# Latents of 24 of 64 decode cache tiles gathered channel-outermost instead of turned on TensorE

## The diff under test

Blocks 2, 4 and 6 (tiles 16 to 23, 32 to 39, 48 to 55) are also gathered from a copy of the cache that the host lays out channel-outermost, page by page: for every page one indirect gather of 128 rows of 1 KB, 8 for a block, into one of two buffers. ScalarE and VectorE read these tiles from SBUF in place of the turned ones in PSUM, and TensorE turns only the rotary keys there. The blocks themselves are still gathered as before, since the weighted sum of latents needs them. GpSimd issues the column gathers of block 2 before the gather of block 2, those of block 4 before the gather of block 4, and those of block 6 behind the gather of block 6; the gathers of blocks 5 and 6 now stand ahead of the work on `dT`. A table `page_of` and a column `row` are loaded, and one VectorE instruction makes the row numbers. The loads of the first two `xT` tiles wait for tile 55, as they share bytes with the buffers, and some tile numbers at which side work starts are moved.

```diff
@@ -70,6 +70,14 @@
 PER = CHUNK // P
+PAGES = CHUNK // PAGE
+SUBS = PAGE // PER
+BY_COLUMN = (2, 4, 6)
+column_slot = lambda c: BY_COLUMN.index(c) % 2
+by_column = lambda t: t // PER in BY_COLUMN
+turns = lambda t: sum(1 for u in range(t + 1) if not by_column(u) or u % BATCH == 0)
 CONSTS = 7
@@ -86,9 +94,9 @@
 LATE_AT = (3, 4)
-Q_SUMS_AT, NEW_AT, TOKENS_AT, HALO_AT, ROTARY_AT = 10, 24, 35, 44, 40
-
-W_SPLIT_AT, X_SPLIT_AT, X_BUFS = 29, 58, 4
+Q_SUMS_AT, NEW_AT, TOKENS_AT, HALO_AT, ROTARY_AT = 10, 24, 39, 45, 41
+W_SPLIT_AT, X_SPLIT_AT, X_BUFS = 34, 61, 4
 PT_BUFS = 4
@@ -119,7 +127,7 @@
                   ("conv_b", FC), ("state_conv", 2 * FC), ("state_pool", NG * HIST), ("g_qn", 1), ("g_kn", 1),
-                  ("keep_halo", 1), ("sub_row", 1), ("new_mask", 1)):
+                  ("keep_halo", 1), ("sub_row", 1), ("new_mask", 1), ("row", 1)):
     COLS[_name] = (_at, _at + _n)
@@ -234,6 +242,7 @@
     mid_at = wide_end
+    x_at = mid_at + 4 * PT * (LAT + RK + RK + DR)
     o = Area(nc, mid_at, mid_at + mid_size)
@@ -253,8 +262,10 @@
     w_ukT = o.place("w_ukT", [P, NH // 2, RK])
+    o.at = x_at + 8 * D
     q_rope, q_rotated = o.place("q_rope", [P, T]), o.place("q_rotated", [DH, NH, T])
     swap_rope = o.place("swap_rope", [P, T])
+    page_of = o.place("page_of", [P, PAST // PAGE], I32)
     o = Area(nc, mid_at, mid_at + mid_size)
@@ -262,7 +273,8 @@
     w_lat_hi = Area(nc, split_at, o.at).place("w_lat_hi", [P, DC, LAT], F32R)
-    x_at = o.at
+    assert o.at == x_at
+    columns = Area(nc, x_at, mid_at + mid_size).place("columns", [P, 2, PAGES, 2, P])
     xT_at = [o.at, o.at + 4 * D]
@@ -301,6 +313,7 @@
     wk_hi, wk_lo = o.place("wk_hi", [P, 2, 2, SCORED], F32R), o.place("wk_lo", [P, 2, 2, SCORED], F32R)
+    page_row = o.place("page_row", [P, PAST // PAGE], I32)
     o = Area(nc, late_at, nc.sbuf_top)
@@ -346,6 +360,12 @@
     d_tiles = TILES + 1
+    columns_landed = lambda c: (columns_in, 16 * PAGES * (BY_COLUMN.index(c) + 1))
+    columns_of = lambda t: columns[:, column_slot(t // PER), :, :, t % PER * SUBS:(t % PER + 1) * SUBS].rearrange("p g c s -> p c g s")
+    turned_of = lambda t: bank(t % 2)[:, 0:2 * P].rearrange("p (c g s) -> p c g s", c=2, s=SUBS)
+    by_page = lambda x: x.rearrange("p c (g s) -> p c g s", s=SUBS)
+    latents_of = lambda t: columns_of(t) if by_column(t) else turned_of(t)
@@ -354,7 +374,7 @@
     own_out = lambda n: bank((1, 2, 3, 1, 3)[n])[:, own_cols(n)] if n < EARLY else bank(7)[:, (n - EARLY) * UW:(n - EARLY + 1) * UW]
-    own_landed = lambda n: (own_in[n], 16) if n < EARLY else (own_in[EARLY], 16 * (OC - EARLY))
+    own_landed = lambda n: (own_in[n], 32 if n == QC - 1 else 16) if n < EARLY else (own_in[EARLY], 16 * (OC - EARLY))
     dec_sums = bank(7)[0:DH, 3 * UW:3 * UW + NH]
@@ -383,6 +403,8 @@
             else:
+                if n == QC - 1:
+                    sp.dma_start(page_of[:], io["page_of"]).then_inc(own_landed(n)[0], 16)
                 sp.dma_start(own_weight(n), io["w_own"][c]).then_inc(own_landed(n)[0], 16)
@@ -422,6 +444,8 @@
             sp.dma_start(x_nat[:, i % X_BUFS, :], io["x_nat"][i]).then_inc(x_nat_in[i % X_BUFS], 16)
+        sp.wait_ge(s["lo_done"], (BY_COLUMN[-1] + 1) * PER)
         for i in range(2):
@@ -487,11 +511,28 @@
+        def gather_columns(c):
+            n = BY_COLUMN.index(c)
+            if n >= 1:
+                pool.wait_ge(*columns_landed(BY_COLUMN[n - 1]))
+            if n >= 2:
+                pool.wait_ge(s["lo_done"], (BY_COLUMN[n - 2] + 1) * PER)
+            for g in range(PAGES):
+                at = bass.IndirectOffsetOnAxis(ap=page_row[:, c * PAGES + g:c * PAGES + g + 1], axis=0)
+                nc.gpsimd.indirect_dma_start(columns[:, column_slot(c), g].rearrange("p c n -> p (c n)"), None, io["cache_cols"], at)\
+                    .then_inc(columns_in, 16)
         pool.wait_ge(s["index_set"], 1)
         pool.wait_ge(*uq_landed(len(GROUPS) - 1))
         gather(0)
         pool.wait_ge(*own_landed(OC - 1))
         gather(1)
+        pool.wait_ge(s["q_done"], len(GROUPS))
+        pool.wait_ge(s["dec_done"], 2)
+        pool.wait_ge(s["index_set"], 2)
+        gather_columns(BY_COLUMN[0])
         gather(2, 6)
@@ -513,6 +554,8 @@
             .then_inc(s["w_lat_scaled"], 1)
+        pool.wait_ge(s["q_spun"], 2)
+        gather_columns(BY_COLUMN[1])
         gather(4, 17)
@@ -523,14 +566,15 @@
         nc.gpsimd.tensor_tensor(qT[0:DH], q_raw[:], q_root[:], ALU.mult).then_inc(s["q_ready"], 1)
+        gather(5, 29)
+        gather(6, 33)
+        gather_columns(BY_COLUMN[2])
         pool.wait_ge(s["q_ready"], 1)
         pool.wait_ge(s["consts_in"], 16 * CONSTS)
         for g, src in enumerate((sum2[:, 0, PRE:W], sum4[:, 0, PRE:W], sum8[:, 0, PRE:W], sum16[:, PRE:W])):
             step(nc.gpsimd.tensor_tensor(dT[:, g, 0:HALO + P], src, counts[:, g, :], ALU.mult))
         nc.gpsimd.tensor_tensor(dT[:, :, 0:HALO + P], dT[:, :, 0:HALO + P], uT[:, :, PRE:W], ALU.subtract).then_inc(s["sums_made"], 1)
-        gather(5, 29)
-        gather(6, 33)
         pool.dma_start(io["pool_own"], uT[:, :, W - HIST:W]).then_inc(s["states_stored"], 16)
@@ -686,13 +730,18 @@
                 pe.wait_ge(s["new_set"], 1)
+            if by_column(t) and t % BATCH:
+                return
             if t >= 2:
                 pe.wait_ge(s["lo_done"], t - 1)
             src, out = tile_of(t), bank(t % 2)
             if t == TILES:
                 nc.tensor.transpose(out[0:DR, 2 * P:3 * P], rotary_keys(t, 1), ident[:])
             elif t % BATCH == 0:
-                nc.tensor.transpose(out[:, 2 * P:3 * P], rotary_keys(t, BATCH), ident[:])
+                rotary = nc.tensor.transpose(out[:, 2 * P:3 * P], rotary_keys(t, BATCH), ident[:])
+            if by_column(t):
+                rotary.then_inc(s["turned"], 1)
+                return
             nc.tensor.transpose(out[:, 0:P], src[:, 0:P], ident[:])
@@ -1084,7 +1133,10 @@
         def c_high(t):
-            act.wait_ge(s["turned"], t + 1)
+            if by_column(t):
+                act.wait_ge(*columns_landed(t // PER))
+            if not by_column(t) or t % BATCH == 0:
+                act.wait_ge(s["turned"], turns(t))
             if t >= 3:
@@ -1092,7 +1144,7 @@
                 run(r_hi[rows, t // BATCH % 2, :], bank(t % 2)[rows, 2 * P:3 * P], copy)
-            run(c_hi[:, t % 3], bank(t % 2)[:, 0:2 * P].rearrange("p (c n) -> p c n", c=2), copy).then_inc(s["hi_done"], 1)
+            run(by_page(c_hi[:, t % 3]), latents_of(t), copy).then_inc(s["hi_done"], 1)
@@ -1129,6 +1181,8 @@
             act.wait_ge(xT_in[i % X_BUFS], 16 * (i // X_BUFS + 1))
+            if i == 0:
+                act.wait_ge(s["lo_done"], (BY_COLUMN[-1] + 1) * PER)
             if i >= 2:
@@ -1362,8 +1416,7 @@
                 tt(r_lo[rows, b, :], bank(t % 2)[rows, 2 * P:3 * P], r_hi[rows, b, :].bitcast(F32), ALU.subtract)
-            tt(c_lo[:, t % 3], bank(t % 2)[:, 0:2 * P].rearrange("p (c n) -> p c n", c=2), c_hi[:, t % 3].bitcast(F32), ALU.subtract)\
-                .then_inc(s["lo_done"], 1)
+            tt(by_page(c_lo[:, t % 3]), latents_of(t), by_page(c_hi[:, t % 3].bitcast(F32)), ALU.subtract).then_inc(s["lo_done"], 1)
@@ -1375,6 +1428,9 @@
         tt(q_rot[0:DR, 0, NH:2 * NH], q_pe[:], q_rot[0:DR, 0, 0:NH].bitcast(F32), ALU.subtract).then_inc(s["q_dec_set"], 1)
+        dve.wait_ge(*own_landed(QC - 1))
+        ts(page_row[:], page_of[:], float(P), col("row"), ALU.mult, ALU.add).then_inc(s["index_set"], 1)
@@ -1687,13 +1743,14 @@
         "keep_halo": np.full((P, 1), float(c > 0), np.float32), "sub_row": part % (PAGE // PER),
-        "new_mask": np.where(part == 0, 0.0, MASKED).astype(np.float32),
+        "new_mask": np.where(part == 0, 0.0, MASKED).astype(np.float32), "row": part,
     }
     per_core = {
         "xo": by_partition(rows.T, DC),
         "x_nat": x.reshape(PT, P, D)[tiles],
         "xT": x.T.reshape(DC, P, PT, P).transpose(2, 1, 0, 3)[tiles],
         "pages": np.repeat(table.T, P // PER, 0),
+        "page_of": np.repeat(a["page_table"][c][None], P, 0),
         "cols": np.concatenate([parts[n] for n in COLS], 1),
@@ -1716,6 +1773,7 @@
         "g_kv": a["g_kv_a"],
+        "cache_cols": a["cache_ckv"][0].reshape(-1, SUBS, PER, 2, P).transpose(0, 4, 3, 2, 1).reshape(-1, 2 * P),
         "cache": np.concatenate([ckv[:, :PER // 2 * RK], a["cache_kpe"][0].reshape(-1, PER * DR), ckv[:, PER // 2 * RK:]], -1),
```

More of the change, by code:

```diff
@@ L333, in build @@
     slot_in = [sem(f"slot_in{n}") for n in range(2)]
+    columns_in = sem("columns_in")
     xT_in = [sem(f"xT_in{n}") for n in range(X_BUFS)]
```

## What the kernel has to compute

```python
def mla_keys(ckv, kpe, w_uk, g_kn):
    k_nope = jnp.einsum('btc,chd->bthd', ckv, w_uk)
    k_pe = jnp.broadcast_to(kpe[:, :, None, :], k_nope.shape[:3] + (QK_ROPE_DIM,)).astype(k_nope.dtype)
    return rms_norm(jnp.concatenate([k_nope, k_pe], axis=-1), qk_gain(g_kn))

# mla_attend_sample, for every page, and then for the new row:
    k = mla_keys(ckv_blk, kpe_blk, w_uk, g_kn).astype(jnp.float32)
    s = jnp.einsum('bqhd,bkhd->bhqk', qf, k) * scale
    m_new = jnp.maximum(m, jnp.max(s, axis=-1))
    ...
    acc = acc * alpha[..., None] + jnp.einsum('bhqk,bkc->bhqc', p, ckv_blk.astype(jnp.float32))
```

## The kernel as it stood

| what | value |
|---|---|
| median of 3 runs | 403.38 us (401.2 to 418.94) |
| the profiled execution: time, and span of its slowest core | 401.19 us, 399.4 us |
| TensorE busy, from 40 us to 220 us | 179.98 of 180 us, granted clock 1.00 |
| VectorE and ScalarE busy, from 120 us to 140 us | 14.53 and 14.95 of 20 us |
| GpSimd busy, from 100 us to 120 us | 10.97 of 20 us |
| GpSimd's issue of one indirect gather (8 of them, 128 rows each) | 1.013 us on average |
| subtraction that ends GpSimd's work on `dT` | from 90.36 us, 1.31 us |
| DMA busy share, 30 to 40, 40 to 50, 60 to 80, 100 to 120 us | 0.57, 0.40, 0.67, 0.74 |
| longest waits of TensorE in the whole run | 4.5 us for the first squares; none other above 1.5 us |

### Profiler output for the unedited kernel

One profiled execution on the slowest core, in us unless ns is written; L12 is line 12 of the kernel. 1 busy time (PEld: TensorE's weight loads), 2 busy tenths in 40 slices (PEclk: granted clock), 3 DMA queues, 4 the chain that ended last, 5 costly groups with the idle time before them and its releaser, 6 DMA issues.

```text
span 399.4 us, 8270 instructions; the slowest of 8 cores (395.9 to 399.4 us)
## 1 busy us (share of the span) xinstructions
PE 385.5 (97%) x3197; PEld 358.5 (90%) x3197; DVE 245.1 (61%) x625; ACT 161.9 (41%) x445; POOL 102.8 (26%) x123
## 2 busy tenths in 40 slices
PE   5888999999999999999999999999999999999996
PEld 5888999999999999997787556799999999999996
DVE  2463485666677677799776556534888888880000
ACT  3114357658777774863457354422211111110000
POOL 2010085492811150586222133302110111010000
PEclk9996999999999999999999999999999999999999
DMA  7975446609688002510000039959789896668900
GB/s 185 319 224 193 151 149 182 215 7 315 86 213 273 7 2 85 180 55 3 18 0 0 2 114 313 362 182 314 291 282 288 294 307 215 216 195 257 296 21 18
DMA packets 16185, 68.18 MB, mean 171 GB/s; under 512 B 2049, under 2 KB 4977, under 8 KB 12177
## 3 DMA queue, kind: packets, MB, share of 16 engines
q1 hardware_dynamic: 14818, 58.01, 45.6%
q0 software_dynamic: 1328, 9.65, 8.3%
HBM read 66.87 MB, written 0.78 MB: 169 GB/s over the span
## 4 chain that ended last, share of the span: by engine, by line
PE 88%; DMA 4%; SPq 3%; issue 2%; DVE 1%; POOL 1%; ACT 0%; POOLq 0%
PE banks L705 24%; PE banks L999 10%; PE banks L1033 10%; PE banks L1007 10%; DMA w_uk<-in_w_uk 4%; PE banks L920 4%; PE banks L852 3%; PE banks L777 2%; PE banks L778 2%; PE banks L866 2%; PE banks L696 2%; PE banks L781 2%; PE banks L912 2%; PE banks L944 2%; PE banks L808 2%
## 5 line engine op out<-in xcount | busy, mean ns | idle before, releaser
L705 PE MATMUL banks<-wk_hi,c_hi 128*128 128x260 f32 x260 | 58.9, 308 | 0.0
L705 PE MATMUL banks<-wk_lo,c_hi 128*128 128x260 f32 x260 | 53.3, 287 | 0.0
L705 PE MATMUL banks<-wk_hi,c_lo 128*128 128x260 f32 x260 | 53.2, 287 | 0.0
L1381 DVE TENSOR_REDUCE d_ss<-sq_d 128x8 f32<-128x512 f32 x65 | 44.4, 682 | 4.5 <-ACT sq_d L1116 1.9
L1365 DVE TENSOR_TENSOR c_lo<-banks,c_hi 128x256 fp32r<-128x256 f32 x65 | 27.2, 420 | 27.3 <-ACT c_hi L1095 26.9
L999 PE MATMUL banks<-h2T,ring 128*128 128x131 f32 x352 | 43.4, 275 | 0.4 <-DVE x1T L1581 0.4
L1007 PE MATMUL banks<-h2T,ring 128*128 128x129 f32 x352 | 42.9, 275 | 0.0
L999 PEld LDWEIGHTS banks<-h2T,ring 128*128 128x128 f32 x352 | 41.4, 190 | 0.6 <-DVE x1T L1581 0.6
L705 PEld LDWEIGHTS banks<-wk_lo,c_hi 128*128 128x128 f32 x260 | 41.2, 193 | 0.0
L705 PEld LDWEIGHTS banks<-wk_hi,c_hi 128*128 128x128 f32 x260 | 40.6, 194 | 0.6 <-ACT d_raw L1117 0.3
L1007 PEld LDWEIGHTS banks<-h2T,ring 128*128 128x128 f32 x352 | 41.0, 191 | 0.0
(11 more groups left out here) (329 smaller groups left out, 753.3 us busy)
## 6 DMA issues: line engine op xcount, KB each, us to landing
ring<-in_w_gu SPq DMA_DIRECT2D x22, 1024.0 KB, 6.8
ring<-in_w_down SPq DMA_DIRECT2D x16, 704.0 KB, 4.6
x_nat<-in_x_nat SPq DMA_DIRECT2D x8, 512.0 KB, 7.1
xT<-in_xT SPq DMA_DIRECT2D x8, 512.0 KB, 4.4
w_o<-in_w_o SPq DMA_DIRECT2D x7, 512.0 KB, 8.9
w_own<-in_w_own SPq DMA_DIRECT2D x4, 512.0 KB, 9.4
w_uq<-in_w_uq SPq DMA_DIRECT2D x2, 576.0 KB, 10.9
w_lat<-in_w_lat SPq DMA_DIRECT2D x1, 1152.0 KB, 6.0
```

Of the source, the lines that this page charges most:

```text
L705: last = nc.tensor.matmul(keys_of(t)[:, a, 0:SCORED], x[:, t % 3, ck, :], w[:, ck, a, :], start=(n == 0), stop=(n == len(terms) - 1))
L1381: vec.tensor_reduce(d_ss[:, t, :], sq_d[:, t % 2, :].rearrange("p (h d) -> p h d", d=DN), AX.X, ALU.add).then_inc(s["summed"], 1)
```

## Measured

The kernel now needs 5.5% more time.

The changed kernel takes 423.81 us (median of 6 runs, 421.43 to 427.2) against 402.52 us (median of 6) before: a ratio of 1.0547, 95% interval 1.0513 to 1.0582. It is slower by 5.5%, some 22 us. The forecast was 402.7 us in a range of 396 to 408. Medians are over all runs, ratios and intervals over the fast runs alone.

The account below looks back on a forecast made before the run. The prediction took TensorE to bound the kernel in the tile loop. From the profiled 401.2 us, minus 5.3 for turns, plus 6.5 for the wait on rotary squares, plus 0.3 for a small load, gave 402.7 us, between 396 and 408.

Parts of the forecast that it names:

- The turns and their price: Tile loop on TensorE: removing 48 turns at 0.11 us each takes 5.3 us off the path.
- The wait for the rotary squares: Block 6's gathers delay first kpe_sq to near 118.5 us; VectorE stands 9 us, TensorE idles 6 us; plus 6.5 us.
- The step that failed: Column gathers of blocks 2 and 4, about 1.0 us per issue on GpSimd, fit into its idle time.
- The clock: The gap in TensorE's work lowers its clock for some microseconds; slower end of 412 us; over 2% slower given 0.08.
- Reading SBUF "should not slow" VectorE: Tiles read from SBUF: ScalarE and VectorE have room and reading SBUF should not slow them; no time added.
- with the wait gone: If issuing 1 KB rows is much cheaper than 9 KB rows, the wait goes and 396.5 us remain.
- a small load ahead of a projection weight: A small load ahead of the third projection weight adds perhaps 0.3 us.

## Review

### Why the prediction was wrong

The main cause of the 22 us: 24 indirect gathers were issued by GpSimd in three bursts of eight, one every 1.22 us (nine in a row with the gather of latents beside each burst), and on one half of the chip's cores each burst held up ScalarE, VectorE and TensorE until about 2 to 3 us after its last issue. With the gathers kept and nothing reading them the kernel took 426.37 us (ratio 1.0537); with rows of 128 bytes instead of 1 KB, 427.4 us; with 16 of the 24 issued one or two at a time, 410.22 us (1.0177), with no more such waits outside the one burst left; with one issue for each block and nothing reading it, 402.44 us (0.9986). So it is neither the bytes nor the reading but the issues in a row, each with its 128 rows; no run tells the issues from their 1024 rows in 10 us.

1. The turns and their price. The forecast took each of 48 turns as 0.11 us of TensorE's chain, 5.3 us in all. The price is right: without turns two tiles' 24 matmuls follow in 2.87 us, and each turn that is left still takes 0.11 us. The gain of 5.3 us as a whole is shown by no run. With VectorE's long wait taken away too, the cores that were not held up averaged 397.9 us against 399.4 us in the kernel before on the same chip, 1.5 us; part of the rest went into TensorE's small waits for VectorE (1.9, 1.1 and 0.6 us on one core, against 1.1 us before), part is not accounted for.

2. The wait for the rotary squares (`kpe_sq`): right in kind, too small in size. The forecast had block 6's eight issues at 1.0 us each, the first squares done near 118.5 us, VectorE standing 9 us and TensorE some 6 us, entered as 6.5 us in the sum. On core 2 an issue took 0.95 us plus 0.30 us to the next, so a block cost 10 us; VectorE stood 10.76 us and TensorE 8.1 us. Cores 0 to 3, which were not held up, had spans of 403.2 to 405.7 us, where the forecast time of 402.7 us stands for a span of about 401. Taking the first sum at tile 46 instead of 41 cut TensorE's wait to 1.9 us.

3. The step that failed: the gathers of blocks 2 and 4 were said to fit into GpSimd's idle time and so to cost nothing. They did fit: on cores 0 to 3 ScalarE never waited more than 0.3 us at a time for columns. But the sum took an issue as time of GpSimd alone, and put no price on what a row of issues does to the other engines, in these blocks or in block 6. The profile before could not show it: its eight indirect gathers were issued singly, 7.9 to 22.6 us apart on core 2. So a term put at nothing became a loss of some 7 us for each burst on four cores. With VectorE's wait taken away, these four averaged 419.3 us and the other four 397.9 us, 21.4 us for three bursts; with one burst left the kernel was 7.1 us above the kernel before.

4. The clock: the forecast named the loss of clock behind a gap as a way to a slower end, with 412 us, and left it out of the sum. It came about. On core 2, TensorE was busy for only 2.39 us between 110 and 120 us, and the granted clock, 1.00 in the ten microseconds before, was 0.84 there and 0.82 in the next ten. A share of 0.82 to 0.84 means that part of the stretch went at the lower of the two levels, 1.2 GHz, instead of 2.4 GHz. On core 7 it was 0.84, 0.83 and 0.83 around the three gaps. What it cost can only be estimated: on core 2 the key matmuls ran from first to last for 127.0 us against 122.1 us before, 4.9 us more; if the turns gave their 5.3 us, the 8.1 us of wait less these leave some 2 us for the clock and small waits together.

5. Reading SBUF "should not slow" VectorE: wrong, though not what decided here. With one issue for each block, one remainder of two SBUF operands took 7.25 us instead of 0.42 us beside GpSimd's subtraction for w_lat_lo, and the kernel took 407.12 us instead of 402.44 us with the tiles turned (3.4 us above and 0.7 us below the kernel before, each on its own chip). In the changed kernel itself the longest such remainder took 2.07 us, on cores 4 to 6: by the time w_lat_lo ran, VectorE had left the columns of block 4 behind and read turned tiles, at 0.41 to 0.42 us each on core 7. The Trainium skill, "SBUF — State Buffer", section "SBUF: two separate sides", says that VectorE and GpSimd share a pair of ports under an exclusive lock, which a VectorE instruction with two SBUF inputs needs against a GpSimd instruction that reads SBUF, and that the loser blocks for the whole instruction. The traces agree on who collides: 7.25 us with both operands in SBUF, at most 0.426 us with one of them in PSUM. The remainder stood there through three instructions of GpSimd one after the other.

Two small things in the sum itself: with the wait gone, 401.2 less 5.3 plus 0.3 is 396.2 and not 396.5 us, and the 0.3 us for a small load ahead of a projection weight was isolated by no run.

What stays open: by which path a burst holds up the other engines, and why on one half of the cores. The records give ScalarE's release as "remote", the profile's name for a release that no record of the core explains. That the engines' instructions arrived late is a rival that was not tested, and one view gives it no support: in the run with one burst left, ScalarE of core 7 was held from 38.8 to 49.5 us, and neither of the two DMA queues marked "instruction" moved a packet there between 38 and 58 us. Whether eight issues with an idle gap of a microsecond or two between them would do was not tried; those shown to be harmless stood at most two indirect gathers in a row, and the closest of the single ones started 1.7 us apart with 0.4 us of other work between them. How long a burst may be was not tried either.

### What to carry to other kernels

Price an indirect gather on GpSimd by its issue, not by its bytes: each took 0.93 to 1.2 us whether a row had 9 KB, 8 KB, 1 KB or 128 bytes, and eight in a row cost half of the chip's cores 7 us although GpSimd had the time for them. A layout that needs eight times the issues must gain more than that, or have them spread one by one between other work. Before an operand of VectorE moves from PSUM to SBUF, look at what GpSimd does at that time; and read every core's span, since the slowest core alone would have hidden that two losses of different kinds lay in one kernel.

### What the runs showed that was not expected

- Bursts of indirect gathers hold up ScalarE, VectorE and TensorE on four of the eight cores: waits marked remote (no record of the core explains the release) of 7.4 to 9.2 us in the first burst of the changed kernel, none in the kernel before, none on the other four cores. On one chip it was cores 4 to 7, on another cores 0 to 3.
- With an eighth of the bytes these waits stay, at 16.3 to 21.8 us in sum; with an eighth of the issues, and of the rows, they are gone. With two thirds of the issues spread between other work, only those of the one burst left remain.
- A VectorE subtraction of 128 x 256 with both operands in SBUF took 7.25 us instead of 0.42 us while GpSimd computed over SBUF.
- Taking 48 turns off TensorE's list brought 1.5 us on the cores that no burst held up, where 5.3 us had been expected.
